# Mixing one dense unit of each recurrence tick with the token transposes

## What was changed

In passes 1 to 3 the unit that stood before RY now follows T, as it already did in pass 0 (at tick 0, which has no T, it stands there alone). Where a unit follows T directly, its matmuls are issued within the transposes: the 48 transposes form 24 pairs, and ahead of the pairs the unit's matmuls are spread evenly, one for every three pairs in the later passes and two for every three in pass 0. The waits for the unit's weights and banks come before the first transpose, and its banks are taken before those of the transposes. The other engines follow the same new order of steps.

```diff
--- before.py
+++ after.py
@@ -428,11 +428,10 @@
             if b: yield "I", t - 1, 4
             if t + 1 < n: yield "S", t + 1, 0
             if 0 <= t - 1 < n: yield "T", t - 1, 0
-            if p == 0 and 1 <= t <= 8: yield "dense", 1, 0
+            if 1 <= t <= 8 or (p > 0 and t == 0): yield "dense", 1, 0
             if r: yield "RU", t - 2, 0
             if a and t < 8: yield "I", t, 2
             if b: yield "I", t - 1, 5
-            if p > 0 and t < 9: yield "dense", 1, 0
             if r: yield "RY", t - 2, 0
             if p > 0 and t == 9: yield "dense", 3, 0
 
@@ -558,8 +557,15 @@
                             m = P.matmul(psb[kb[n]][hs, (kc - k0) * 128:(kc - k0 + 1) * 128], lhsT=src[hs, kc, tcol(ci)], rhs=QR[hs, kc, ci, :], start=True, stop=True)
                 m.then_inc(*done("pe.sc", n, p, ci))
 
-        def tokens(p, ci):
-
+        def tokens(p, ci, unit=None):
+
+            if unit is not None:
+                stage, i, oc = unit
+                q.wait_ge(*wready(stage, p, i))
+                sg, w = segs(p), wt(stage, p, i)
+                until = [("dve.u", p, (i // 2) * 4 + oc, si, 1) if stage == "glu" and i % 2 == 1 else ("act.gate", stage, p, i, oc, si) for si in range(len(sg))]
+                bs = [bank(ALL, (stage, p, i, oc, si), until[si]) for si in range(len(sg))]
+                wide = [(si, k) for si in range(len(sg)) for k in range(KC)]
             if ci == 8:
                 q.wait_ge(*on("dve.hs", KC - 1))
             q.wait_ge(*on("dve.mix", "proj", p, 11, 1, len(segs(p)) - 1))
@@ -567,6 +573,13 @@
             for n, src, o, cols in (("K", Khs if ci == 8 else Kt, 0, slice(0, 64) if ci == 8 else tcol(ci)),
                                     ("B", Bhs if ci == 8 else Bt, 512, slice(0, 64) if ci == 8 else tcol(ci)), ("V", Vv, 0, tcol(ci))):
                 for kc in range(KC):
+                    if unit is not None:
+                        at_ = "KBV".index(n) * KC + kc
+                        for si, k in wide[at_ * len(wide) // 24:(at_ + 1) * len(wide) // 24]:
+                            c0, c1 = sg[si]
+                            m = P.matmul(psb[bs[si]][:, 0:c1 - c0], lhsT=w[:, k, oc * 128:(oc + 1) * 128], rhs=hT[:, k, c0:c1], start=(k == 0), stop=(k == KC - 1))
+                            if k == KC - 1:
+                                m.then_inc(*done("pe.mm", stage, p, i, oc, si))
                     for hs in HALVES:
                         m = P.transpose(out=bfv(kv if n == "V" else kb)[hs, o + kc * 64:o + (kc + 1) * 64], in_=src[hs, kc, cols], identity=identb[hs, hs])
                 if n != "K":
@@ -663,11 +676,15 @@
 
         def wkv(p):
             units = dense_units(p)
-            for step, ci, lev in wkv_order(p):
+            order = list(wkv_order(p))
+            within = {x + 1: order[x + 1][1] for x in range(len(order) - 1) if order[x][0] == "T" and order[x + 1][0] == "D"}
+            for x, (step, ci, lev) in enumerate(order):
+                if x in within:
+                    continue
                 if step == "S":
                     scores(p, ci)
                 elif step == "T":
-                    tokens(p, ci)
+                    tokens(p, ci, units[within[x + 1]] if x + 1 in within else None)
                 elif step == "I":
                     inverse(p, ci, lev)
                 elif step == "RX":
```

## What the kernel has to compute

```python
def _wkv_scan(r, decay, k, v, kk, a, s0):
    def step(s, inp):
        r_t, w_t, k_t, v_t, kk_t, a_t = inp
        sk = jnp.einsum('bhvk,bhk->bhv', s, kk_t)
        s = (s * w_t[:, :, None, :]
             - sk[..., None] * (kk_t * a_t)[:, :, None, :]
             + v_t[..., None] * k_t[:, :, None, :])
        return s, jnp.einsum('bhvk,bhk->bhv', s, r_t)
...
    h = _rms_norm(x, pre_mix_g)
    proj = h @ w_in
    u = u_val * jax.nn.sigmoid(u_gate)          # columns 0..2047 of proj
    gate_b = jax.nn.sigmoid(proj[..., i1 + D_MODEL:])
    y, s_new = _wkv_scan(r, decay, k, v, kk, a, wkv.astype(jnp.float32))
```

## The kernel as it stood

| | |
|---|---|
| median of 3 runs | 2107.46 us (2099.99 to 2111.7) |
| the profiled execution | 2101.76 us, span 2100.4 us on the slowest core |
| cores | 2066.7 to 2100.4 us |
| PE busy | 1741.0 us (83%) |
| DVE, ACT busy | 969.5 us (46%), 997.0 us (47%) |
| chain that ended last | PE 63%, issue 9%, DVE 9%, ACT 8%, DMA 7% |

### One profiled run, no edit

One profiled execution on the slowest core, in us unless ns is written; L12 is line 12 of the kernel. 1 busy time (PEld: TensorE's weight loads), 2 busy tenths in 40 slices (PEclk: granted clock), 3 DMA queues, 4 the chain that ended last, 5 costly groups with the idle time before them and its releaser, 6 DMA issues.

```text
span 2100.4 us, 55171 instructions; the slowest of 8 cores (2066.7 to 2100.4 us)
## 1 busy us (share of the span) xinstructions
PE 1741.0 (83%) x21892; PEld 973.5 (46%) x21892; DVE 969.5 (46%) x1538; ACT 997.0 (47%) x2032; POOL 439.0 (21%) x552
## 2 busy tenths in 40 slices
PE   3867767598799977789799977788799977789798
PEld 1436654254354435644444445543454445644443
DVE  2585514523431675435441674434440674445432
ACT  4755533543432844554442854544342844554421
POOL 4231132114100321121300321121300321122300
PEclk9888989699899989999999999999999998999999
DMA  7350145888585642177797632177797532177695
GB/s 142 45 86 4 24 102 119 157 191 138 123 156 90 141 76 43 24 144 154 147 172 132 147 63 43 24 140 147 135 187 138 142 70 43 24 146 156 118 164 119
DMA packets 89711, 231.91 MB, mean 110 GB/s; under 512 B 40115, under 2 KB 54451, under 8 KB 74069
## 3 DMA queue, kind: packets, MB, share of 16 engines
q0 software_dynamic: 33840, 171.39, 47.5%
q1 hardware_dynamic: 55621, 57.00, 9.4%
HBM read 375.07 MB, written 15.27 MB: 186 GB/s over the span
## 4 chain that ended last, share of the span: by engine, by line
PE 63%; issue 9%; DVE 9%; ACT 8%; DMA 7%; POOL 2%; SPq 0%; DVEq 0%; ACTq 0%; POOLq 0%
PE psall L491 20%; PE psall L917 11%; PE psall L888 9%; PE psall L833 3%; DMA wball<-w_wide 3%; PE psall L607 2%; DMA SH<-taps 2%; PE psall L587 2%; PE psall L558 2%; PE psall L858 1%; PE psall L877 1%; PE psall L571 1%; POOL SH L1741 1%; DVE SH L1428 1%; DMA SH<-SH 1%
## 5 line engine op out<-in xcount | busy, mean ns | idle before, releaser
L491 PE MATMUL psall<-hT,wball 128*128 128x512 bf16 (+2 forms) x2320 | 473.3, 359 | 35.8 <-DMA wball<-w_wide 19.3
L491 PEld LDWEIGHTS psall<-hT,wball 128*128 128x128 bf16 x2320 | 201.3, 101 | 265.9 <-issue 83.7
L917 PE MATMUL psall<-SH 128*128 128x512 bf16 (+1 forms) x1088 | 237.5, 379 | 0.0
L1466 DVE TENSOR_TENSOR SH<-psall,SH 128x512 bf16<-128x512 f32 x161 | 106.7, 687 | 193.1 <-ACT SH L1076 174.8
L888 PE MATMUL psall<-SH 128*128 128x512 bf16 (+1 forms) x1088 | 192.5, 338 | 1.0 <-ACT SH L1277 1.0
L917 PEld LDWEIGHTS psall<-SH 128*128 128x128 bf16 (+1 forms) x1088 | 106.0, 99 | 130.1 <-issue 5.9
L888 PEld LDWEIGHTS psall<-SH 128*128 128x128 bf16 x1088 | 89.7, 99 | 98.5 <-issue 4.5
L1079 ACT CAST SH<-psall 128x512 bf16<-128x512 f32 x161 | 95.6, 604 | 77.1 <-PE psall L587 77.0
L833 PE MATMUL psall<-SH 128*64 128x512 bf16 x1024 | 123.0, 394 | 10.3 <-DMA SH<-taps 10.1
L587 PE MATMUL psall<-SH 64*64 64x64 bf16 x4128 | 100.0, 198 | 28.5 <-issue 16.6
L1359 DVE SCALAR_TENSOR_TENSOR SH<-psall,pneg,SH 128x512 bf16<-128x512 f32 (+1 forms) x104 | 77.2, 742 | 94.1 <-ACT SH L965 79.4
(11 more groups left out here) (257 smaller groups left out, 3182.7 us busy)
## 6 DMA issues: line engine op xcount, KB each, us to landing
SH<-w_wide POOLq DMA_DIRECT2D x64, 1024.0 KB, 13.1
wball<-w_wide POOLq DMA_DIRECT2D x56, 1024.0 KB, 10.0
wball<-w_narrow POOLq DMA_DIRECT2D x52, 512.0 KB, 11.0
SH<-taps POOLq DMA_DIRECT2D x32, 512.0 KB, 9.0
xu<-x_p SPq DMA_DIRECT2D x22, 512.0 KB, 6.8
SH<-xu SPq DMA_DIRECT2D x64, 135.5 KB, 8.6
gain<-gains SPq DMA_DIRECT2D x16, 512.0 KB, 6.6
y_p<-SH SPq DMA_DIRECT2D x16, 512.0 KB, 2.7
```

The costliest lines, as they stand in the source:

```text
L491: m = P.matmul(psb[bs[si]][:, 0:c1 - c0], lhsT=w[:, k, oc * 128:(oc + 1) * 128], rhs=rhs[:, k, c0:c1], start=(k == 0), stop=(k == nk - 1))
L917: m = P.matmul(psb[ks[b]][0:r, :], lhsT=aT[:, fg * 8 + f, b * 128:b * 128 + r], rhs=w[:, f, :], start=(fg == 0 and f == 0), stop=(fg == 3 ...
L1466: V.tensor_tensor(out=zof(ci, lev), in0=zz, in1=zof(ci, lev - 1), op=ALU.add).then_inc(*done("dve.ZZ", p, ci, lev))
```

## Expected

The prediction took TensorE to set the pace of the recurrences. It summed +58 us for trips, -10 for instruction fetching and -3 for the moved unit to a stated +43 us, giving 2150 us, range 2098 to 2190.

## Timing with the edit

The kernel now needs 2.6% more time.

The changed kernel is slower: 1.0263 times the kernel before, 95% interval 1.0202 to 1.0325. On the 2104 us of before in the same comparison that is 2159 us, 55 us more. The plain median of its four runs is 2184.26 us (2157.66 to 2250.45), because disturbed runs are in it; the ratio leaves them out.

The account below looks back on a forecast made before the run.

Parts of the forecast that it names:

- what bounds the recurrence: Recurrence of a later pass: TensorE sets the pace, busy 129 of 158 us, so its gains or losses mostly become the kernel's.
- +58 for the trips: Mixed transposes and unit, all four passes: 288 more round trips between quadrant and full-array matmuls at 0.2 us, +58 us.
- -10 for instruction fetching: Before transposes, TensorE starved 16.6 us of instructions; slow dense matmuls between them let fetching catch up, -10 us.
- -3 for the moved unit: Later passes: the earlier unit frees VectorE for the state sum, while the update waits sooner for U; together -3 us.
- The price of a trip: Around a dense unit in the trace before: 0.24 us lost per round trip, 0.36 at another; 0.2 taken.
- gaps would move when the unit moves: From second state product to next dense unit: the stretch grows longer without a unit, so fetching gaps move there; no separate size.

## Review

### Why the prediction was right

**The main cause.** The changed kernel takes 2.6% more (ratio 1.0263, 1.0202 to 1.0325; 55 us) because TensorE loses 0.22 us on each round trip between 64x64 quadrant matmuls and full-array matmuls, and the mixing makes 288 more of them. Free of other waits, transposes and unit take 4.28 us in a later pass where they take 2.71 us when the unit stands whole behind the transposes, and 6.29 us for 2.94 in pass 0: 24 x 1.57 + 8 x 3.35 = 64 us. With the unit moved but whole, the kernel took 1.0008 times before (0.9988 to 1.0029). With the inserted matmuls mixed at the same places as pairs of quadrant matmuls (which leaves out half of each sum), the PSUM banks taken in the old order, it took 0.9987 (0.9971 to 1.0003), and with full-array matmuls at those places and the same banks 1.0258 (1.0238 to 1.0279). So neither the new place nor the mixing as such is what costs, but the change of tile shape, 57 us between the last two.

**The direction and the sum.** The prediction said slower, 2150 us, 43 us over before, in a range of 2098 to 2190. It is 2159 us by the ratio, 2184 by the plain median. It took TensorE as what bounds the recurrence, and that held: the four recurrences grew by 56 us and the kernel by 55. Its terms, +58 for the trips, -10 for instruction fetching and -3 for the moved unit, add up to +45, not to the +43 that it states; that changes nothing. That the sum came within 12 us of the measured time is in part luck: what it missed below and what it missed above nearly cancel.

**The price of a trip.** It was read from a whole dense unit in the trace before: 1.97 us between the small matmuls around it, of which eight matmuls explain 1.73, so 0.24 us, and 0.36 at another unit. From this the prediction took 0.2, lest the start of a group be counted as a switch, and 58 us. Measured were 0.22 us and 64 us. The price holds in pass 0 with its 64-column matmuls too, so it doesn't depend on how long the inserted matmul streams. With the unit cut into four groups a tick in place of eight or sixteen, a tick lost 0.69 us for three extra trips: the loss goes by the trip. The Trainium skill says in "TensorEngine Tiling (Array Packing)", Key Properties, that changing the tiling mode, and not just the tile, drains TensorE. The traces agree: 0.10 us is lost after the full-array matmul and 0.11 before the next one, and with tiles of one shape nothing is, six transposes and one inserted piece taking 0.31 us for 0.53. With inserted matmuls of 128x64, whose weight loads have 64 columns like those of the transposes, it is 0.55 us, so a wide weight load is not the cause.

**What comes back from instruction fetching.** The prediction counted 10 us: TensorE starved 16.6 us before transposes, and slow matmuls among them would let the fetching catch up. The mechanism held and the size was half of what came: before the transposes 12.3 to 16.6 us fell to 5.8 to 7.3, about 8 us, and over all lines of the recurrences TensorE's idle time that no other engine explains fell from 47 to 25 us (medians of the cores with all records). That this is mostly fetching shows in the kernel before: on one core seven of ten gaps before transposes ended 1.3 to 1.6 us after a 16 KB packet of the instruction queue had landed. That gaps would move when the unit moves held too: with the unit moved but whole it was 60 us.

**The step that failed: the move of the unit.** The prediction gave it 3 us of gain, VectorE being freer for the state sum. With the unit moved but whole the kernel took 1.0008 times before (0.9988 to 1.0029), so there is no gain to measure. In the waits view the last state product, now without a unit ahead of it, waits more for ScalarE's copy of U (the kernel before, then the one with the unit moved but whole):

```profile
PE psall L644 <- ACT SH L1111: 4.3, 5, 1.2
```

```profile
PE psall L657 <- ACT SH L1128: 6.2, 8, 1.4
```

**What the prediction left out: the banks.** In the mixed code the unit takes its PSUM bank ahead of the transposes, and about eight banks on a product of the inverse finds it still held until ScalarE's sigmoid is done, which stands behind three copies of transposes and that of U. With quadrant matmuls this was worth 0.64% (1.0051 against 0.9987 with the banks in the old order), 13 us. In the changed kernel, where the transposes and the unit take longer and the same waits are 14.8 us, taking the banks in the old order removed them, but other products of the inverse then waited 5.8 us for the sigmoid, and the time (1.0258) can't be told from 1.0263 with its interval; how much of the 55 us they make there is open. The waits of the changed kernel fit its time: 64 us of trips, 21 less of such idle time and 13 more of waiting for the sigmoid give 56 us. So a term put at half its size and one left out nearly cancelled in the forecast. This is an account and not a proof, as one wait can be another's slack: with the unit moved but whole TensorE had 13 us more of such idle time, and the kernel took only 2 us more.

**The clock.** In pass 0 the granted clock fell from 0.903 to 0.825, which the prediction did not foresee. By the estimate from the spacing of matmul starts this cost 6 us there and came back in the later passes, 23 us in all before and after. The mixed stretches themselves kept their length in pass 0, 6.28 to 6.39 us for nine in ten of them.

### What to carry to other kernels

Before mixing small and full-array matmuls on TensorE, read from the trace what one unit costs between its small neighbours, from start to start, less its own streaming; multiply by the trips that are added. Here that one subtraction gave the largest term of the forecast within a tenth. Group matmuls by tile shape and change shape as seldom as possible; if something must fill the gaps of small matmuls, filler of the same tile shape cost TensorE nothing here. When the issue order changes, look also at the order in which rotating PSUM banks are taken, since it decides whose release the eighth product behind it waits for.

### What the runs showed that I had not expected

- A switch to a tile of 128 rows and 64 columns cost as much as one to 128x128: period 0.55 us against 0.53, though each weight load is as narrow as those of the transposes.
- Mixing in one tile shape cost nothing on TensorE: six transposes and a pair of 64x64x512 matmuls have a period of 0.31 us, exactly their streaming.
- TensorE's busy share says little here: 129 of 158 us before, 133 after, with 2% fewer matmul records in the slower kernel.
- Missing matmul records look like waits: one missing record in each of 32 units read as 8 us of "issue" before the transposes. A core that has all records showed 7.3 us there in place of 16.5.
